# First norm after the mixer in two VectorE operations a tile, and the last block's first up products on halves of the tokens

**Profile.** The page is one execution under the profiler, slowest core; times in us unless marked ns, Lnnn a source line. Parts: engine busy times, 40 slices in busy tenths (PEclk is TensorE's granted clock), DMA queues, the critical chain, the costliest instruction groups (busy, mean ns, idle before and its releaser), DMA issues.

```text
span 3177.6 us, 51362 instructions; the slowest of 8 cores (3150.0 to 3177.6 us)
## 1 busy us (share of the span) xinstructions
PE 2955.5 (93%) x15435; PEld 1365.5 (43%) x15710; DVE 1934.2 (61%) x3113; ACT 1352.0 (43%) x2045; POOL 1272.6 (40%) x1354
## 2 busy tenths in 40 slices
PE   4698777899999999999999999999999999999888
PEld 2243333344444444444444444444444444444343
DVE  4353655663776557754677647765586646774486
ACT  3585246543453425443253424534253433534151
POOL 6134224163344533365242634455333743434141
PEclk9799889999999999999999999999999999999989
DMA  9899999856655769476674867567684875656543
GB/s 280 276 330 311 297 308 299 271 184 206 194 162 187 205 211 219 156 221 202 194 196 154 221 208 206 172 176 201 205 227 160 216 209 184 177 183 170 184 135 128
DMA packets 270621, 669.29 MB, mean 211 GB/s; under 512 B 99984, under 2 KB 130704, under 8 KB 258192
## 3 DMA queue, kind: packets, MB, share of 16 engines
q1 hardware_dynamic: 232368, 535.16, 57.4%
q0 software_dynamic: 24304, 81.01, 8.0%
q10 hardware_dynamic: 13680, 49.81, 4.0%
HBM read 528.29 MB, written 85.46 MB: 193 GB/s over the span
## 4 chain that ended last, share of the span: by engine, by line
PE 71%; DMA 11%; DVE 6%; POOL 5%; issue 4%; ACT 2%; SPq 0%; ACTq 0%; DVEq 0%; POOLq 0%
PE PS L472 34%; PE PS L570 10%; PE PS L777 7%; PE PS L698 5%; POOL T L1546 3%; PE PS L713 3%; PE PS L536 3%; DMA Y<-weights 3%; PE PS L740 2%; DMA WR<-weights_bf 2%; DMA RET<-weights 1%; ACT WR L810 1%; PE PS L623 1%; DMA SF<-weights 1%; PE PS L604 1%
## 5 line engine op out<-in xcount | busy, mean ns | idle before, releaser
L472 PE MATMUL PS<-BA,WR 128*128 128x512 bf16 x3256 | 741.0, 384 | 36.6 <-DVE FR L1117 25.6
L472 PE MATMUL PS<-BB,WR 128*128 128x512 bf16 x3012 | 691.4, 382 | 27.4 <-DMA WR<-weights_bf 9.4
L1117 DVE SCALAR_TENSOR_TENSOR FR<-PS,PAR,FR 128x511 f32<-128x511 f32 x704 | 507.9, 746 | 71.4 <-ACT ZHT L1071 33.7
L472 PEld LDWEIGHTS PS<-BA,WR 128*128 128x128 bf16 x3328 | 328.1, 99 | 439.8 <-issue 59.6
L472 PEld LDWEIGHTS PS<-BB,WR 128*128 128x128 bf16 x3072 | 299.8, 98 | 381.7 <-issue 36.0
L570 PE MATMUL PS<-WR,BB 128*128 128x512 bf16 x1997 | 448.3, 381 | 7.8 <-DVE XFS L1114 2.7
L1546 POOL TENSOR_TENSOR RET<-FR 128x512 bf16<-128x512 f32 x176 | 226.3, 1286 | 491.9 <-ACT FR L1058 491.9
L1068 ACT ACTIVATE FR<-PS,PAR 128x512 f32<-128x512 f32 x352 | 272.7, 778 | 239.1 <-PE PS L472 209.6
L1546 POOL TENSOR_TENSOR RET<-XFS 128x512 bf16<-128x512 f32 x128 | 160.0, 1269 | 449.5 <-DVE XFS L1114 448.1
L777 PE MATMUL PS<-WR,RET 128*128 128x512 bf16 x1290 | 290.5, 383 | 20.1 <-DVE ST L1114 11.4
L570 PEld LDWEIGHTS PS<-WR,BB 128*128 128x128 bf16 x2048 | 200.3, 98 | 249.4 <-issue 13.6
(11 more groups left out here) (154 smaller groups left out, 3623.9 us busy)
## 6 DMA issues: line engine op xcount, KB each, us to landing
WR<-weights_bf SPq DMA_DIRECT2D x651, 512.0 KB, 4.7
weights_bf<-WR ACTq DMA_DIRECT2D x95, 512.0 KB, 10.5
Y<-weights SPq DMA_DIRECT2D x32, 1024.0 KB, 10.0
RET<-weights SPq DMA_DIRECT2D x29, 1024.0 KB, 12.4
h_kept<-T POOLq DMA_DIRECT2D x32, 512.0 KB, 4.5
T<-h_kept SPq DMA_DIRECT2D x32, 512.0 KB, 7.9
GV<-rowvecs POOLq DMA_DIRECT2D x31, 512.0 KB, 8.9
RET<-UM SPq DMA_DIRECT2D x112, 135.0 KB, 6.0
```

The costliest lines, as they stand in the source:

```text
L472: ins = pe.matmul(out, lhsT=W[:, kt, cols], rhs=X[:, kt, :], start=kt == 0, stop=kt == 7)
L1117: return dve.scalar_tensor_tensor(out=out, in0=in0, scalar=scalar, in1=in1, op0=op0, op1=op1)
```

**Old kernel.**

| | before |
|---|---|
| profiled execution, device time | 3179.21 us |
| its span (slowest core) | 3177.6 us |
| spans of the 8 cores | 3150.0 to 3177.6 us |
| PE busy | 2955.5 us, 93% |
| DVE busy | 1934.2 us, 61% |
| ACT busy | 1352.0 us, 43% |
| POOL busy | 1272.6 us, 40% |
| mean granted TensorE clock of core 0 | 0.977 |

**Computes.**

```python
h = layer_norm(x, ln0_g, ln0_b)
z = h @ w_in[i]
...
h = layer_norm(DEEPNORM_ALPHA * h + mix @ w_out[i], ln1_g[i], ln1_b[i])   # the first norm after the mixer
a = causal_depthwise_conv(h @ w_ffn_up[i], ffn_dw_w[i], ffn_dw_b[i])
a_gate, a_val = jnp.split(a, 2, axis=-1)
f = (jax.nn.silu(a_gate) * a_val) @ w_ffn_down[i]
e = (p[i] @ w_ple[i]) * jax.nn.sigmoid(h @ w_ple_gate[i] + b_ple_gate[i])
h = layer_norm(DEEPNORM_ALPHA * h + f + e, ln2_g[i], ln2_b[i])
```

**Change tried.** The gain and the bias are applied by two operations of VectorE, (T - mean) * GV into T and T * rstd + BV into XB, and ScalarE's `normalise(1, ...)` is gone. Since T now lacks rstd, GpSimd multiplies it in ahead of its addition; its four additions all stand behind the fourth rstd. In the last block, the first chunk's four groups of up products are each done in two parts: tokens 0 to 255 after tiles 0 and 1, tokens 256 to 511 after tiles 2 and 3.

```diff
@@ TensorE, behind the w_out product
                 else:
-                    for tt in range(4):
-                        h1t(b, tt)
+                    h1t(b, 0)
+                    h1t(b, 1)
+                    for tt in range(2):
+                        pe.wait_ge(*P.freed(("h1t", b, tt)))
+                    Wu = [chunk(b, (("ug", "uv")[part], 0), 8, ("up", b, 1, part)) for part in range(2)]
+                    ups = [(q, part, take(("up", b, q, part))) for q in range(2) for part in range(2)]
+                    for q, part, bk in ups:
+                        mm8(bk[:, 0:256], Wu[part], slice(q * 128, (q + 1) * 128), BA[:, :, 0:256])
+                    h1t(b, 2)
+                    h1t(b, 3)
                 for tt in range(4):
                     pe.wait_ge(*P.freed(("h1t", b, tt)))
-                for jp in range(11):
+                if b + 1 == nblk:
+                    for q, part, bk in ups:
+                        mm8(bk[:, 256:512], Wu[part], slice(q * 128, (q + 1) * 128),
+                            BA[:, :, 256:512]).then_inc(P.full_sem(("up", b, q, part)), 1)
+                for jp in range(b + 1 == nblk, 11):
@@ ScalarE
-                    normalise(1, b, 0)
-                    normalise(1, b, 1)
-                    normalise(1, b, 2)
                     conv_gate(b + 1, 2)
                     conv_gate(b + 1, 3)
                     cast(b, 56)
-                    normalise(1, b, 3)
                     h1t_out(b, 0)
...
                 else:
-                    for tt in range(4):
-                        normalise(1, b, tt)
@@ VectorE
             def h1_out(b, tt):
-                dve.wait_ge(l_norm[1], 4 * b + tt + 1)
                 dve.wait_ge(*gv_at("g1", b))
-                tt2(T[:, tt, :], T[:, tt, :], GV[:], ALU.mult).then_inc(b1_mul, 1)
+                dve.wait_ge(l_var[1], 4 * b + tt + 1)
+                stt(T[:, tt, :], T[:, tt, :], lnc(1, tt, 12), GV[:], ALU.subtract, ALU.mult).then_inc(b1_mul, 1)
                 dve.wait_ge(b1_mul, 4 * b + tt + 1)
                 dve.wait_ge(*bv_at("b1", b))
-                tt2(XB[:, tt, :], T[:, tt, :], BV[:], ALU.add).then_inc(xb1_made, 1)
+                dve.wait_ge(l_rs[1], 4 * b + tt + 1)
+                stt(XB[:, tt, :], T[:, tt, :], lnc(1, tt, 14), BV[:], ALU.mult, ALU.add).then_inc(xb1_made, 1)
@@ GpSimd
             def h1_add(b, tt):
                 pool.wait_ge(xb1_made, 4 * b + tt + 1)
+                step(pool.tensor_scalar(out=T[:, tt, :], in0=T[:, tt, :], scalar1=lnc(1, tt, 14), scalar2=1.0, op0=ALU.mult, op1=ALU.mult))
+                settle()
                 tt2(T[:, tt, :], T[:, tt, :], BV[:], ALU.add).then_inc(h1_made, 1)
@@ GpSimd, in the block's loop
                 rstd(1, b, 2)
-                h1_add(b, 0)
                 rstd(1, b, 3)
-                for tt in range(1, 4):
+                for tt in range(4):
                     h1_add(b, tt)
```

**Forecast.** The prediction took TensorE to pace every block but the last, where it waits. It added +14 us for seven blocks and -6 us for the last, +8 us, to a 3188 us base: 3196 us, range 3165 to 3222 us.

**After the run.** New time over old: 1.0043, so close to no change.

The changed kernel took 3188.22 us (median of 22 runs, 3180.61 to 3692.39), the kernel before 3175.68 us (22 runs, 3166.39 to 3696.77). The ratio of the two is 1.0043, with a 95% interval of 1.0027 to 1.0058, so the change costs 9 to 18 us. These medians are of all runs, and some executions of every kernel (here those over 3.3 ms: 8 of before, 4 of after; all three of the last experiment's kernel) take longer because one or both dies run at a lower clock, so they are left out of every ratio and of the other medians, and a mean core span over timed runs is taken from the dies whose four cores had a granted clock of at least 0.975.

A forecast was written before the change was run, and what follows sets the result against it.

The forecast's parts named there:

- Pace and slack: Around the first norm, every block but the last: TensorE paces the kernel, with about 0.5 us of slack for tile 3.
- The term of seven blocks, +14 us: Seven blocks before the last: GpSimd's work makes tile 3 2 to 3 us later, TensorE loses about 2 us each.
- The last block, -6 us: Last block: half products fill 3.5 us of TensorE's wait, and tile 3 comes some 2 to 3 us sooner without normalise.
- The base: Whole kernel before the change: taken as 3188 us, between the median and the lowest run.
- The sum of +8 us: Whole kernel: +14 us in seven blocks and -6 us in the last, a quarter of a per cent slower.

The follow-up runs named there:

- the last experiment's kernel: Against the changed kernel: GpSimd's first addition put back ahead of the fourth rstd, its multiply of T left out; no comparable whole-kernel time, mean core span 3154.2 us.

**Why the prediction was wrong.**

**The measured outcome and its main cause.** The kernel became 0.43% slower (medians 3175.68 and 3188.22 us). The cause is that GpSimd and VectorE take turns on tiles in SBUF: the change gives GpSimd a 1.11 us multiply a tile more and moves its first addition to where VectorE makes tiles 2 and 3. VectorE's operations of 1.28 us then take up to 3.45 us, tile 3 comes late, and TensorE, which sets the pace, waits for it in each of blocks 0 to 6. From the end of the `w_out` product to the end of the transposes (the stretch, below) a middle block takes 20.9 us in place of 19.1 us; over seven blocks that is 13.4 us. With GpSimd's multiplies and additions held back until all four tiles were made, none of VectorE's operations on the tiles was stretched and the 20.9 us fell back to 19.1 us. That kernel was no faster, though (ratio to the kernel before 1.0046): its up products took 12.8 us more over six blocks, in waits for weights.

The Trainium skill, "SBUF — State Buffer", section "SBUF: two separate sides", describes a port pair that the two engines share as an exclusive lock: a VectorE operation with two SBUF inputs and a GpSimd operation that reads SBUF exclude each other for a whole instruction. The traces agree: a VectorE operation on two SBUF tensors took 3.04 us beside a GpSimd addition, two that read PSUM and SBUF took 1.27 us together beside a GpSimd multiply.

**Pace and slack: right.** The prediction held that TensorE paces blocks 0 to 6 and that tile 3 had 0.5 us to spare. With VectorE's new operations and GpSimd's work as it was (no multiply, the first addition in its old place) the stretch stayed at 19.1 us; with the multiply, or with the addition moved, it grew. In the changed kernel tile 3 came 1.9 us later (20.0 us behind the end of the `w_out` product in place of 18.1 us), and the stretch grew by 1.8 us.

**The term of seven blocks, +14 us: right in size.** Tile 3 was to come 2 to 3 us late and to cost TensorE about 2 us in each of seven blocks; it measured +13.4 us. The prediction put it to the multiply and the additions' later, unbroken run together; the runs showed that either is enough. The multiply alone, with the first addition in its old place, gives 20.6 us, the later place alone, without the multiply, 20.4 us.

**The last block, -6 us: the sum near, one part wrong.** It measured -5.1 us, and that it came so near is in part luck. Half products of the first up products were to fill 3.5 us of TensorE's wait; the rest of the gain was to come from tile 3 being ready 2 to 3 us sooner without ScalarE's normalise. It was not: in the profiled executions tile 3 came 16.4 us behind the end of the `w_out` product before and 16.5 us after. With the norm's part alone, the products not split, the last block's stretch from the `w_out` product to the first gate product stayed at 97.0 us. It was GpSimd's work, not ScalarE's, that held tile 3 there: with normalise gone and GpSimd's work as before, tile 3 came after 16.8 to 16.9 us (cores 0 to 3); with GpSimd's work held back until all four tiles were made, after 13.3 us. Even then the first gate product came after 92.1 us, as in the changed kernel, since the transposes of tiles 2 and 3 now stand behind the half products, and these ended no sooner. The gain is the split's: alone it brought 97.0 us to 93.1 us, both parts together to 92.1 us. The half products took 5.63 us in TensorE's wait, where the prediction put 3.5 us; the granted clock was low then, as it was when the first whole products ran before (one line of the timeline after, then busy times by window: window, its length, busy us of PE, PEld, DVE, ACT and POOL with counts, then the granted clock, the DMA share and GB/s; first the kernel before, then after):

```profile
3035.43 5.63 PE L472 MATMUL PS<-BA,WR 128*128 128x256 bf16 x32 [1.90 <-ACT BA L848]
```

```profile
3012.00:3029.00 17.00, 3.18 (x30) 2.59 (x31) 15.65 (x16) 5.33 (x5) 13.81 (x10) 0.67 0.29 112
3031.00:3036.00 5.00, 4.57 (x14) 1.90 (x16) 0.46 (x2) 0.78 (x1) 1.91 (x3) 0.63 0.60 140
3036.00:3045.00 9.00, 8.95 (x43) 4.10 (x42) 7.04 (x12) 4.92 (x7) 1.38 (x2) 1.00 0.66 186
```

```profile
3025.00:3035.00 10.00, 1.62 (x16) 1.23 (x16) 9.04 (x10) 2.05 (x2) 6.42 (x7) 0.71 0.46 171
3035.00:3041.00 6.00, 5.57 (x34) 4.19 (x35) 5.76 (x4) 0.00 (x0) 5.85 (x3) 0.62 0.01 3
3043.00:3047.00 4.00, 3.31 (x31) 3.00 (x32) 3.55 (x4) 0.64 (x2) 3.85 (x4) 1.00 0.00 0
```

In both kernels TensorE had mostly stood still before (3.18 us busy of 17 us, 1.62 us busy of 10 us). A mean of 0.62 or 0.63 over 5 or 6 us is a mix of the two levels, 1.2 and 2.4 GHz. The slow part of the restart, which before fell on whole up products behind the last transposes, now falls on half products inside the wait.

**The base: the step that failed.** The prediction took 3188 us as the time of the kernel before, between the median (3203.65 us) and the lowest (3172.32 us) of three runs, added 8 us and gave 3196 us. Twenty-two runs put the kernel before at 3175.68 us. The sum said slower, but the number it was added to was 12 us too high, and what came out stood under the 3203.65 us measured before the change: read against that, it forecast a faster kernel, and the kernel became slower. That 3196 us lies only 8 us over the measured 3188.22 us is partly luck, a base too high and a sum too small. The profiled execution of before (3179.21 us) and the lowest run were the better guides. The sum of +8 us itself is close to the +8.6 us between the mean spans of the two profiled executions, but under the interval of the timed runs, 8.6 to 18.4 us.

**Left open.** The timed runs lose more than the 8.6 us that the traces place: the medians without the runs over 3.3 ms lie 14.7 us apart (3171.8 and 3186.5 us), and the mean core span over timed runs went from about 3159 to 3171.3 us. The profiled execution of the kernel before, with 3162.2 us, was some 3 us longer than its other runs, which accounts for most of the difference. So the change costs the mean core about 12 us, and some 4 us of them are not placed. The time is that of the slowest core, and single cores lose some us in a block to waits for weights in the up products: core 1 of the changed kernel took 82.9 us for those of block 6, where the undisturbed ones take 76.

**What to carry to other kernels.**

Work taken from an engine that isn't on the path gives nothing (here ScalarE's normalise in blocks 0 to 6), and the engine that takes it over may share something with the one that is: before moving elementwise work on SBUF tiles to GpSimd, look in the timeline for two-operand VectorE operations next to it that are longer than their median, and count those waits. Moving GpSimd's work later isn't free either, since what stands behind it in its program (here three loads) moves too. When the sum is a quarter of a per cent, take the base from the profiled execution and the lowest runs rather than from the median of three.

**What the runs showed of the hardware that was not expected.**

GpSimd's additions are stretched as well as VectorE's operations: 3.31 us in place of 2.35 us where VectorE's operation had begun 0.18 us ahead of the addition. Two causes that each make a tile late did not add: the multiply lengthened the stretch by 1.5 us a block, the later place of the first addition by 1.3 us, both together by 1.8 us. Half products put into a wait of TensorE can take all of it: 32 of them took 5.63 us at a mean granted clock of 0.62. And the weights of the up products come in with so little to spare that the kernel with GpSimd's work held back, whose transposes never waited in those blocks, took 12.8 us more there over six blocks (mean of the cores).
